# Compression network's first layer: float32 products replaced by split f32r products that stand between the last values' products

## The chip, the cores and the metric

The kernel runs on one core of one Trainium2 chip. The metric is the device time of one launch in microseconds (us). Before the change it is 1224.7 us, the median of three runs (1224.31, 1224.70, 1227.16). A launch has five in-order instruction streams: TensorE (PE, matrix products, with its weight loads shown apart as PEld), VectorE (DVE), ScalarE (ACT), GpSimd (POOL) and SyncE (SP, which here only issues DMAs). They run beside each other and hand work over by semaphores: an instruction that waits for a semaphore holds up all that is queued behind it on its own engine.

## The reference, cut to what matters

The program is one decoder layer over 1024 tokens of width 1024: projections, three families of attention heads, an output projection and a feed-forward network. The change touches one small part, the compression network of the first family. Keys and values of 64 columns are cut into 63 overlapping blocks of 32 tokens, a position term is added, and each block of 2048 numbers goes through a two-layer network:

```python
def nsa_compress(kv, pos, w1, b1, w2):
    nc = (s - NSA_CMP_LEN) // NSA_CMP_STRIDE + 1          # 63 blocks
    idx = jnp.arange(nc)[:, None] * NSA_CMP_STRIDE + jnp.arange(NSA_CMP_LEN)[None]
    blocks = (kv[:, idx] + pos).reshape(b, nc, NSA_CMP_LEN * d)
    return jax.nn.silu(blocks @ w1 + b1) @ w2
```

It runs twice, for keys and for values. `blocks @ w1` is a 63 x 2048 by 2048 x 256 product.

## The kernel before, in words

Most products of this kernel are made in f32r, a format that keeps fewer bits of a float32 number. To keep the accuracy, an operand is cut into a high part (ACT copies it to f32r) and a low part (DVE subtracts the high part from the number), and high times high, high times low and low times high are summed in PSUM.

The stage around the change stands between 50 and 140 us, in `mixers`, and its order is written out by hand for each engine. The names that matter:

- `values(t)`, t = 0 to 7, on PE: the value projections of 128 tokens, eight steps k of six products each, 262 columns wide. `values_keep(t)` on ACT takes the result out of PSUM.
- The table products (L1035, L1036) stand between `values(6)` and `values(7)`. They fill PSUM banks 4 to 7. DVE copies them out (L1437, L1438, semaphore `tab_copied`).
- `compressed(h)` on ACT lays out keys and values for the blocks. DVE then adds the position term, 16 instructions for the keys and 16 for the values (L1433), into `blk`.
- `phi_hidden(c)`, c = 0 to 7, on PE (L1012): the first layer, in plain float32, after `values(7)`. The weights are stationary, the 63 block columns move. It writes PSUM bank 4 and so waits for `tab_copied` once.
- `piece(s)` (L997): a quarter of a projection's half, six products 512 columns wide, which needs weights that `cut_hi(n)` (ACT) and `cut_lo(n)` (DVE) have cut into two parts, in buffers `wH` and `wL` of three places each (`W_ITEMS`). Pieces 32 to 35 follow `phi_hidden`.
- The silu on `hid` (DVE L1451, ACT L1267, DVE L1455 to L1459, semaphore `silu_step`) runs beside these four pieces. PE then makes the second layer (L1045, L1047) and goes on with pieces 36 to 40.
- `half_keep(8)`, `cut_hi(10)`, `query_hi(0)` on ACT, `half_scale(8)` on POOL and `cut_lo(10)`, `query_lo(0)` on DVE (L1468) make the first queries. SP spreads them by four DMAs (L819), and the first scores on PE (L1079) wait for these.
- `half_hi_cut(h)` on ACT (L1225, L1226) and `half_lo(h)` on DVE (L1399, L1400), for h = 2, 3, 6, 7, cut keys into two parts, in before right after `values_keep(7)`, beside `phi_hidden`.

From piece 36 on a planner sets the order of all engines. Its costs and due times are not touched, so the order from there is the same.

Of the kernel before, what the change touches and what calls it, by code (L numbers as in the profile page):

```python
# [494 lines left out]
def mixers(nc, core, x_rows, w_first, w_tiles, w_values, ln_pre, cmp, rel_bias, onehot, sinks, grp_g, w_out, ln_post, ln_ffn_pre, tables, keep):  # L495
# [16 lines left out]
    NPHI = 8  # L512

    with ExitStack() as st:
# [23 lines left out]
        with ExitStack() as early:  # L538
            hid, sig = sb("hid", [P, 4, NC_CMP], F32, early), sb("sig", [P, 4, NC_CMP], F32, early)
        with ExitStack() as early:  # L540
            rows_sb = sb("rows_sb", [P, 4, S], F32, early)
# [6 lines left out]
        with ExitStack() as early:  # L548
            blk = sb("blk", [P, 2, 16, NC_CMP], F32, early)
            sb("under_blk", [P, 2560], F32, early)  # L550
            mask_raw = sb("mask_raw", [P, 2, P], F32, early)
            ones = sb("ones", [P, P], F32, early)
# [12 lines left out]
        with ExitStack() as early:  # L565
            gain = sb("gain", [P, KT], F32, early)
            w2s = sb("w2", [P, 2, 2, HD], F32, early)
            poss = sb("pos", [P, 2, 16], F32, early)
# [49 lines left out]
        first_loads = [("wf", i) for i in range(FIRST_TILES)] + [("wv", k) for k in range(KT)] + [("w", 4)] + [("phi", c) for c in range(NPHI)]  # L618
# [15 lines left out]
        def wait_emptied(eng, kind, i):  # L634
            if kind == "wf":
                eng.wait_ge(wL_done, 2 * i + 2)
            elif kind == "wv":
                eng.wait_ge(wL_done, KT + i + 1)
            elif kind == "w":
                eng.wait_ge(wL_done, KT + 2 * i + 2)  # L640
            else:
                eng.wait_ge(phi_done, i + 1)
# [122 lines left out]
        def cuts_before(n):  # L765
            return n if n < KT else KT + n
# [4 lines left out]
        def sp_program(sp, o):  # L771
# [71 lines left out]
            def load_out(k):  # L843
                if k < RING:
                    sp.wait_ge(arg_ready, len(stick_rows))
                    sp.wait_ge(wL_done, KT + 2 * NTT)
# [68 lines left out]
        def pe_program(pe, o):  # L915
# [51 lines left out]
            def values(t):  # L967
# [12 lines left out]
                ins.then_inc(v_done, 1)  # L980

            def piece(s):
                h, n = s // 4, item_of(s)
                hf, q, bank = h % 2, s % 4, half_bank(h)
                pe.wait_ge(wL_done, KT + n + 1)
# [15 lines left out]
            def phi_hidden(c):  # L1001

                i = c // 4
                if c == 0:
                    pe.wait_ge(tab_copied, 2)
                wait_loaded(pe, "phi", c)
                pe.wait_ge(blk_done, i + 1)
                w = slot("phi", c).rearrange("p (kt m) -> p kt m", m=256)
                for k in range(4):
                    for a in range(2):  # L1010
                        kt = 4 * (c % 4) + k
                        ins = pe.matmul(ps[:, 4, (2 * i + a) * 64:(2 * i + a) * 64 + NC_CMP],  # L1012
                                        w[:, k, a * P:(a + 1) * P], blk[:, i, kt, :],
                                        start=(c == 0 and k == 0 and a == 0), stop=(kt == 15), skip_group_check=True)
                ins.then_inc(phi_done, 1)
# [13 lines left out]
            for t in range(1, NT - 1):  # L1029
                values(t)  # L1030
# [126 lines left out]
        def act_program(act, o):  # L1157
# [33 lines left out]
            def cut_hi(n):  # L1191
                if n == 0:
                    act.wait_ge(consts_in, 16)
                else:
                    wait_loaded(act, "wf" if n < KT else "w", n // 2)
                before = n - W_ITEMS
                if before >= KT:
# [58 lines left out]
            for n in range(KT, FIRST_ITEMS - 1):  # L1256
                cut_hi(n)
# [4 lines left out]
            for t in range(5, NT):  # L1262
                values_keep(t)
            for h in (2, 3, 6, 7):
                half_hi_cut(h)
            act.wait_ge(silu_step, 1)
            act.activation(sig[:], hid[:], ACT.Exp, scale=-1.0).then_inc(e_done, 1)  # L1267
            half_keep(EARLY)
# [23 lines left out]
            def stick_exp(q):  # L1292
# [7 lines left out]
                else:  # L1300
                    act.wait_ge(phi_done, NPHI)
# [66 lines left out]
        def dve_program(dve, o):  # L1368
# [25 lines left out]

            def half_lo(h):
# [30 lines left out]
            for n in range(KT, FIRST_ITEMS - 1):  # L1426
                cut_lo(n)
            for i_, src in ((0, kc2), (1, vc2)):
                if i_ == 0:
                    dve.wait_ge(small_in, 16 * 6)  # L1430
                    dve.wait_ge(early_kept, scale_kept_at + 2)
                for kt in range(16):
                    ins = dve.tensor_scalar(blk[:, i_, kt, :], src[:, 2 * kt:2 * kt + 16 * (NC_CMP - 1) + 1:16],  # L1433
                                            poss[:, i_, kt:kt + 1], None, ALU.add)
                ins.then_inc(blk_done, 1)
            dve.wait_ge(pe_set, tab_at)
            dve.tensor_copy(tf[:], ps[0:4, 4:7, :].rearrange("p a b -> p (a b)")[:, 0:FULL_T]).then_inc(tab_copied, 1)  # L1437
            dve.tensor_copy(tsw[:], ps[0:8, 7, 1:1 + SWA_T]).then_inc(tab_copied, 1)  # L1438
            dve.wait_ge(gate_exp, NT)
# [6 lines left out]
            for h in (2, 3, 6, 7):  # L1446
                half_lo(h)
            dve.wait_ge(tab_out, 32)
            dve.wait_ge(phi_done, NPHI)
            for q in range(4):  # L1450
                ins = dve.tensor_scalar(hid[:, q, :], ps[:, 4, 64 * q:64 * q + NC_CMP], b1s[:, q // 2, q % 2:q % 2 + 1],  # L1451
                                        None, ALU.add)
            ins.then_inc(silu_step, 1)
            dve.wait_ge(e_done, 1)
# [4 lines left out]
            dve.tensor_tensor(hid[:], hid[:], sig[:], ALU.mult).then_inc(silu_step, 1)  # L1459
            cut_lo(FIRST_ITEMS - 1)  # L1460
# [1416 lines left out]
```

## Time and profile before

| | before |
|---|---|
| median of three runs | 1224.7 us |
| profiled execution | 1224.95 us |
| its span, first to last instruction | 1223.1 us |
| PE busy | 1205.3 us |
| DVE busy | 860.3 us |
| ACT busy | 609.1 us |
| `phi_hidden` on PE | 102.54 to 116.83 us |

The profiled execution is 1.85 us longer than its span. It is 0.25 us above the median, so it stands for the three runs. A row of the timeline gives the start, the duration and the number of instructions that were merged. A matmul's duration includes its passage through the pipeline: matmuls overlap, and what one costs in a stream is the distance from start to start.

### The profile page before, as it was taken

How to read it: one execution, taken by the hardware profiler on the slowest of the kernel's cores; microseconds unless marked ns; L12 is line 12 of the kernel's file. 1: busy time of each engine (PE TensorE's matmuls, PEld its weight loads, DVE VectorE, ACT ScalarE, POOL GpSimd, SP SyncE). 2: the span in 40 equal slices, each digit the busy share in tenths (PEclk: the TensorE clock that was granted, in tenths of full speed). 3: DMA queues.
4: the chain of work that ended last, by engine and by line, in shares of the span. 5: the costliest groups of instructions: out<-in, count | busy, mean ns of one | idle time of the engine just before them, and what ended most of it. 6: DMA issues, size and time to landing. Idle time of an engine off the chain costs nothing.

```text
span 1223.1 us, 18751 instructions
## 1 busy us (share of the span) xinstructions
PE 1205.3 (99%) x6586; PEld 1036.8 (85%) x6586; DVE 860.3 (70%) x1638; ACT 609.1 (50%) x1172; POOL 180.0 (15%) x153
## 2 busy tenths in 40 slices
PE   9999999999999999999999999999999999999997
PEld 7899788888999999888888888888888888888886
DVE  6423797968779765547966765756657568887888
ACT  5442787757677755434743333333333345544443
POOL 5230211111100000111001112201122021000014
PEclk9999999999999999999999999999999999999999
DMA  7303511137733000323213323133231356643443
GB/s 246 123 1 122 121 43 45 40 108 174 177 105 100 24 19 18 103 87 121 87 44 112 129 86 121 66 115 129 87 129 60 139 198 225 240 161 115 153 175 138
DMA packets 66834, 137.13 MB, mean 112 GB/s; under 512 B 8552, under 2 KB 27248, under 8 KB 66741
## 3 DMA queue, kind: packets, MB, share of 16 engines
q1 hardware_dynamic: 66596, 135.67, 34.7%
q8 instruction: 53, 0.87, 0.3%
q14 instruction: 41, 0.33, 0.1%
q10 hardware_dynamic: 144, 0.26, 0.1%
HBM read 90.52 MB, written 28.60 MB: 97 GB/s over the span
## 4 chain that ended last, share of the span: by engine, by line
PE 79%; DVE 9%; issue 4%; ACT 4%; DMA 3%; SPq 1%; POOL 0%; DVEq 0%; POOLq 0%; ACTq 0%
PE ps L2548 32%; PE ps L2578 14%; PE ps L1134 8%; PE ps L2492 4%; PE ps L1114 4%; PE ps L978 4%; PE ps L997 3%; PE ps L923 2%; PE ps L1079 2%; PE ps L1087 2%; PE ps L1012 1%; DVE ring L1515 1%; DMA m_qs<-m_qn 1%; PE ps L1145 1%; DVE m_rows_sb L1522 1%
## 5 line engine op out<-in xcount | busy, mean ns | idle before, releaser
L2548 PE MATMUL ps<-f_topH,f_W 128*128 128x512 f32 x704 | 220.7, 389 | 0.8 <-DVE f_W L2339 0.8
L2548 PEld LDWEIGHTS ps<-f_topH,f_W 128*128 128x128 f32 x704 | 132.1, 188 | 28.7 <-DVE f_W L2339 1.3
L2339 DVE TENSOR_TENSOR f_W<-f_scr,f_W 128x512 fp32r<-128x512 f32 (+1 forms) x128 | 89.8, 704 | 86.9 <-ACT f_W L2102 86.8
L2548 PE MATMUL ps<-f_topL,f_W 128*128 128x512 f32 x352 | 136.9, 389 | 0.0
L1134 PE MATMUL ps<-V,m_tw 128*128 128x66 f32 (+1 forms) x1056 | 127.8, 272 | 0.1
L2578 PE MATMUL ps<-f_headH,f_W 128*128 128x512 f32 x408 | 127.4, 389 | 0.5 <-DVE QT L2372 0.5
L1134 PEld LDWEIGHTS ps<-V,m_tw 128*128 128x128 f32 x1056 | 125.2, 192 | 2.6 <-DVE m_mix_n L1565 1.3
L2548 PE MATMUL ps<-f_headH,f_W 128*128 128x512 f32 x352 | 114.7, 390 | 0.0
L2102 ACT CAST f_W<-f_scr 128x512 fp32r<-128x512 f32 (+1 forms) x128 | 77.6, 610 | 30.0 <-PE ps L2578 15.7
L2578 PEld LDWEIGHTS ps<-f_headH,f_W 128*128 128x128 f32 x408 | 76.6, 188 | 16.7 <-issue 0.9
L2339 DVE TENSOR_TENSOR f_W<-ring,f_W 128x512 fp32r<-128x512 f32 x60 | 59.6, 1006 | 33.4 <-ACT f_W L2102 33.3
L2578 PE MATMUL ps<-f_headL,f_W 128*128 128x512 f32 x204 | 79.4, 389 | 0.0
L2548 PEld LDWEIGHTS ps<-f_topL,f_W 128*128 128x128 f32 x352 | 66.1, 188 | 13.7
L2548 PEld LDWEIGHTS ps<-f_headH,f_W 128*128 128x128 f32 x352 | 66.1, 188 | 13.7
L1320 ACT COPY m_tw<-ps 128x512 f32<-128x512 f32 (+1 forms) x104 | 57.7, 570 | 34.5 <-PE ps L1134 22.5
L2548 PE MATMUL ps<-f_headL,f_W 128*128 128x512 f32 x176 | 68.5, 389 | 0.0
L2578 PE MATMUL ps<-f_b22H,f_W 128*128 128x512 f32 x208 | 65.2, 389 | 0.0
L2492 PE MATMUL ps<-o_w,o_mH 128*128 128x512 f32 x224 | 60.5, 392 | 0.0
L997 PE MATMUL ps<-m_hH,m_wH 128*128 128x512 f32 x144 | 59.4, 413 | 0.7 <-ACT QT L1217 0.7
L2548 PE MATMUL ps<-f_b22H,f_W 128*128 128x512 f32 x176 | 57.7, 389 | 0.0
L2372 DVE TENSOR_TENSOR QT<-ps,QT 128x512 f32<-128x512 f32 x68 | 46.7, 686 | 15.7 <-PE ps L2578 15.7
L997 PE MATMUL ps<-m_hH,m_wL 128*128 128x512 f32 x144 | 56.6, 393 | 0.0
(283 smaller groups left out, 2644.0 us busy)
## 6 DMA issues: line engine op xcount, KB each, us to landing
act_pairs<-QT SPq DMA_DIRECT2D x77, 256.0 KB, 4.2
m_qs<-m_qn SPq DMA_DIRECT2D x128, 128.0 KB, 2.4
ring<-in_ffn_w_up SPq DMA_DIRECT2D x22, 512.0 KB, 3.7
f_stage<-act_pairs SPq DMA_DIRECT2D x40, 256.0 KB, 3.5
ring<-in_ffn_w_gate SPq DMA_DIRECT2D x19, 512.0 KB, 4.5
f_scr<-act_pairs SPq DMA_DIRECT2D x37, 256.0 KB, 3.3
ring<-in_ffn_w_down SPq DMA_DIRECT2D x11, 512.0 KB, 5.4
f_pair_up<-in_ffn_w_down SPq DMA_DIRECT2D x11, 512.0 KB, 6.8
```

The costliest lines, as they stand in the source:

```text
L923: return pe.matmul(ps[:, h, :], w[:, k % W_ITEMS, (h // 2) * P:(h // 2 + 1) * P], a[:, k, half_cols(h)], start=first, stop=last)
L978: ins = pe.matmul(ps[:, b + a, 0:VW_HALF], h[:, k, tok], wv[:, w, k, a * VW_HALF:(a + 1) * VW_HALF], start=(k == 0 and h is hH and w == 0) ...
L997: ins = pe.matmul(ps[:, bank, :], w[:, n % W_ITEMS, cols], a[:, k, hf * HALF:(hf + 1) * HALF], start=(k == 0 and w is wH and a is hH), sto ...
L1114: ins = pe.transpose(ps[:, bank, i * P:(i + 1) * P], rows, ident[:])
L1134: ins = pe.matmul(ps[:, SUMS, wide * i:wide * (i + 1)], tw[:, t % W_SLOTS, P * i:P * i + P], v, start=(kb == 0 and i == 0), stop=(kb == jo ...
L1320: act.copy(out, src).then_inc(kept_by["act"], 1)
L2102: act.copy(slot_part(s, 0), source(s)).then_inc(hi_done, 1)
L2339: dve.tensor_tensor(slot_part(s, 1), source(s), slot_part(s, 0).bitcast(F32), ALU.subtract).then_inc(lo_done, 1)
L2372: dve.tensor_tensor(part, product_, part, ALU.add).then_inc(y_added, 1)
L2492: ins = pe.matmul(ps[:, 2 * (t % 2) + hf, :], m[:, t % 2, k, :], w[k][:, a, hf * HALF:(hf + 1) * HALF], start=(k == 0 and m is mH and a == ...
L2548: ins = pe.matmul(ps[:, bank, :], whole[:, w, cols], halves[h][:, k0 + k, col:col + HALF], start=(begins and k == 0 and w == 0 and h == 0) ...
L2578: ins = pe.matmul(ps[:, bank, :], whole[:, w, k * P:(k + 1) * P], block(n)[h], start=(begins and k == 0 and w == 0 and h == 0), stop=(k == ...
```

## The change

The first layer is made in f32r. The blocks are cut into a high and a low part that lie side by side as 126 stationary columns, and the weights move, 256 columns of the high part and 256 of the low part over the same stationary columns. The result has 126 rows (63 of the high parts, 63 of the low parts) and 256 columns for keys and 256 for values. ACT copies it out (`hid_rows`), and four small products (`phi_turn`) with a folded identity add the two sets of rows and turn the result, so that it stands as before, now in bank 5.

The weights are cut like the others: 16 items of 512 columns, `phi_hi` on ACT and `phi_lo` on DVE, through the same three places of `wH` and `wL`. The 16 groups of four products stand between the steps k of `values(6)` and `values(7)`. The table products move ahead of `values(6)`. `cut_hi` and `cut_lo` of items 8 and 9 move behind the 16 items; the load of their tile moves behind the weights of the network. `half_hi_cut` and `half_lo` of h = 6, 7 move behind the silu.

```diff
+            def phi_hidden(m):
...
+                if m == 0:
                     pe.wait_ge(tab_copied, 2)
...
+                if m % 8 == 0:
+                    pe.wait_ge(blk_done, 3 * i + 3)
+                pe.wait_ge(wL_done, phi_cuts(m))
+                for k in range(2):
+                    for w in (wH, wL):
+                        ins = pe.matmul(ps[0:2 * NC_CMP, 4, 256 * i:256 * i + 256], blk[:, i, 2 * (m % 8) + k, :],
+                                        w[:, m % W_ITEMS, 256 * k:256 * k + 256], start=(m == 0 and k == 0 and w is wH),
+                                        stop=(m % 8 == 7 and k == 1 and w is wL), skip_group_check=True)
+                ins.then_inc(phi_done, 1)
+
+            def phi_turn():
+
+                pe.wait_ge(e_done, 1)
+                for q in range(4):
+                    ins = pe.matmul(ps[:, 5, 64 * q:64 * q + NC_CMP], hid_rows[:, q * P:(q + 1) * P], fold[:], start=(q == 0), stop=True,
+                                    skip_group_check=True)
                 ins.then_inc(phi_done, 1)
...
-            for t in range(1, NT - 1):
+            for t in range(1, NT - 2):
                 values(t)
...
-            values(NT - 1)
-            for c in range(NPHI):
-                phi_hidden(c)
+            values(NT - 2, {k: (k,) for k in range(KT)})
+            values(NT - 1, {0: (8, 9), 1: (10, 11), 2: (12,), 3: (13,), 4: (14,), 5: (15,)})
             for s in range(EARLY_PIECE, FIRST_PIECE):
                 piece(s)
+                if s == EARLY_PIECE:
+                    phi_turn()
...
+            def phi_hi(m):
+                wait_loaded(act, "phi", m // 2)
+                if m < W_ITEMS:
+                    act.wait_ge(first_done, KT - 1 + EARLY)
+                else:
+                    act.wait_ge(phi_done, m - W_ITEMS + 1)
+                act.copy(wH[:, m % W_ITEMS, :], phi_half(m)).then_inc(wH_done, 1)
...
+            act.wait_ge(phi_done, PHI_ITEMS)
+            act.copy(hid_rows[:], ps[0:2 * NC_CMP, 4, :]).then_inc(e_done, 1)
```

On DVE the stretch between the table of tokens and the silu shows the move best. The names: `m_blk` and `QT` hold the blocks, `m_wL` the low parts of weights, `m_tf` and `m_tsw` the copied tables, `m_KSb` the cut keys, `m_hid` the first layer's result. Before:

```order
L1392 TENSOR_TENSOR m_wL<-ring,m_wH 128x512 x2
L1433 TENSOR_SCALAR m_blk<-QT,m_pos 128x63 x32
L1437 COPY m_tf<-ps 4x1151
L1438 COPY m_tsw<-ps 8x383
L1440 TENSOR_SCALAR gate<-gate 128x96
```

Now, the same stretch of DVE:

```order
L1479 TENSOR_SCALAR QT<-QT,m_pos 128x63 x16
L1483 CAST m_blk<-QT 128x16x63
L1485 TENSOR_TENSOR m_blk<-QT,m_blk 128x16x63
L1479 TENSOR_SCALAR QT<-QT,m_pos 128x63 x16
L1483 CAST m_blk<-QT 128x16x63
L1485 TENSOR_TENSOR m_blk<-QT,m_blk 128x16x63
L1437 TENSOR_TENSOR m_wL<-ring,m_wH 128x512 x3
L1489 COPY m_tf<-ps 4x1151
L1490 COPY m_tsw<-ps 8x383
L1437 TENSOR_TENSOR m_wL<-ring,m_wH 128x512 x13
L1432 TENSOR_TENSOR m_wL<-ring,m_wH 128x512 x2
L1496 TENSOR_SCALAR gate<-gate 128x96
```

The two copies of the tables stand behind four more block instructions and three weight subtractions, and 15 weight subtractions follow them.

On PE, in the changed kernel, the tables and the first group of the layer stand like this (`m_oh_r`, `m_ext_r`: the tables' operands; `m_wv`: values' weights):

```order
L1053 MATMUL ps<-m_oh_r,m_ext_r 66x128
L1054 MATMUL ps<-m_oh_r,m_ext_r 66x384
L986 MATMUL ps<-m_wv,m_hH 128x262 [waits m_v_kept]
L986 MATMUL ps<-m_wv,m_hH 128x262 x3
L986 MATMUL ps<-m_wv,m_hL 128x262 x2
L1022 MATMUL ps<-m_wH,m_blk 126x256 [waits m_wL_done,m_blk_done,m_tab_copied]
L1022 MATMUL ps<-m_wL,m_blk 126x256
L1022 MATMUL ps<-m_wH,m_blk 126x256
L1022 MATMUL ps<-m_wL,m_blk 126x256
L986 MATMUL ps<-m_wv,m_hH 128x262 x4
L986 MATMUL ps<-m_wv,m_hL 128x262 x2
L1022 MATMUL ps<-m_wH,m_blk 126x256 [waits m_wL_done]
```

One step of `values(6)` stands between the tables and the wait for their copies; before, all of `values(7)` did.

On DVE behind the cuts of the projections, in the changed kernel (`m_sig`: the silu's factor, `m_KSa`: compressed keys, `m_qn`: queries):

```order
L1443 TENSOR_TENSOR m_KSb<-QT,m_KSb 64x512 [waits m_half_hi]
L1444 TENSOR_TENSOR m_KSb<-QT,m_KSb 64x512
L1507 TENSOR_SCALAR m_hid<-ps,m_b 128x63 [waits m_phi_done,m_tab_out]
L1507 TENSOR_SCALAR m_hid<-ps,m_b 128x63 x3
L1511 TENSOR_SCALAR m_sig<-m_sig 128x252 [waits m_e_done]
L1513 RECIPROCAL m_sig<-m_sig 128x252 [waits m_silu_step]
L1515 TENSOR_TENSOR m_hid<-m_hid,m_sig 128x252 [waits m_silu_step]
L1443 TENSOR_TENSOR m_KSb<-QT,m_KSb 64x512 [waits m_half_hi]
L1444 TENSOR_TENSOR m_KSb<-QT,m_KSb 64x512
L1443 TENSOR_TENSOR m_KSb<-QT,m_KSb 64x512 [waits m_half_hi]
L1444 TENSOR_TENSOR m_KSb<-QT,m_KSb 64x512
L1432 TENSOR_TENSOR m_wL<-ring,m_wH 128x512 [waits m_wH_done]
```

Two pairs of key subtractions that stood ahead of the silu now stand between it and `cut_lo(10)`, the compressed keys and the first queries, which come next.

## Rows read from the trace of the kernel before

**Rows 1.** The page: busy time of PE, and its granted clock in 40 slices
```profile
PE 1205.3 (99%) x6586; PEld 1036.8 (85%) x6586; DVE 860.3 (70%) x1638; ACT 609.1 (50%) x1172; POOL 180.0 (15%) x153
...
PEclk9999999999999999999999999999999999999999
```

**Rows 2.** Timeline of PE: start, duration, line, tiles, count, idle before it
```profile
90.12 0.65 PE L978 MATMUL ps<-m_wv,m_hH 128*128 128x262 f32 x4
...
95.98 0.68 PE L1035 MATMUL ps<-m_oh_r,m_ext_r 65*66 65x512 f32 x3
...
102.54 14.48 PE L1012 MATMUL ps<-m_blk,ring 128*128 128x63 f32 x128
116.83 0.48 PE L997 MATMUL ps<-m_hH,m_wH 128*128 128x512 f32 x1
...
122.49 0.44 PE L1045 MATMUL ps<-m_hid,m_w 128*64 128x63 f32 x4
...
123.09 0.50 PE L997 MATMUL ps<-m_hH,m_wH 128*128 128x512 f32 x1
...
130.34 0.33 PE L1079 MATMUL ps<-m_KSb,m_qs 128*128 128x128 f32 x1 [0.15 <-DMA m_qs<-m_qn]
...
136.17 0.38 PE L1079 MATMUL ps<-m_KSb,m_qs 128*128 128x256 f32 x1 [1.48 <-DMA m_qs<-m_qn]
```

**Rows 3.** Timeline of DVE, 40 to 130 us
```profile
55.28 1.23 DVE L1419 TENSOR_TENSOR m_diag<-ident,m_rs 128x1024 f32<-128x1024 f32 x1 [1.78 <-POOL m_rs L892]
...
56.50 0.19 DVE L1423 CAST m_ext_r<-m_ext 65x70 fp32r<-65x70 f32 x1
...
81.95 6.05 DVE L1433 TENSOR_SCALAR m_blk<-QT,m_pos 128x63 f32<-128x63 f32 x32 [11.23 <-ACT QT L1237]
96.88 1.34 DVE L1437 COPY m_tf<-ps 4x1151 f32<-4x1151 f32 x1 [8.87 <-PE ps L1036]
98.15 0.53 DVE L1438 COPY m_tsw<-ps 8x383 f32<-8x383 f32 x1
...
103.17 0.22 DVE L1442 CAST m_identr<-ident 128x128 fp32r<-128x128 f32 x1
...
117.12 0.85 DVE L1451 TENSOR_SCALAR m_hid<-ps,m_b 128x63 f32<-128x63 f32 x4 [6.74 <-PE ps L1012]
...
120.55 0.42 DVE L1459 TENSOR_TENSOR m_hid<-m_hid,m_sig 128x252 f32<-128x252 f32 x1
123.73 1.38 DVE L1392 TENSOR_TENSOR m_wL<-ring,m_wH 128x512 fp32r<-128x512 f32 x1 [2.76 <-ACT m_wH L1201]
...
125.39 0.76 DVE L1468 TENSOR_TENSOR m_qn<-QT,m_qn 128x256 fp32r<-128x256 f32 x2
126.86 0.69 DVE L1392 TENSOR_TENSOR m_wL<-ring,m_wH 128x512 fp32r<-128x512 f32 x1 [0.71 <-ACT m_wH L1201]
```

**Rows 4.** Timeline of ACT, 60 to 125 us
```profile
67.63 1.14 ACT L1201 CAST m_wH<-ring 128x512 fp32r<-128x512 f32 x2
...
81.23 0.62 ACT L1237 COPY QT<-QT 64x512 f32<-64x512 f32 x1
...
102.74 0.27 ACT L1185 ACTIVATE gate<-ps,m_neg_rs 128x12 f32<-128x12 f32 x1 [5.70 <-PE ps L978]
...
103.48 0.61 ACT L1225 CAST m_KSb<-QT 64x512 fp32r<-64x512 f32 x1
...
122.59 0.60 ACT L1217 ACTIVATE QT<-ps 128x512 f32<-128x512 f32 x1 [4.17 <-PE ps L997]
```

**Rows 5.** Timeline of POOL at the silu's end
```profile
123.27 1.30 POOL L899 TENSOR_TENSOR QT<-QT 128x512 f32<-128x512 f32 x1 [50.15 <-ACT QT L1217]
```

**Rows 6.** DMA issues: tile, queue, count, KB each, median us from issue to landing
```profile
ring<-in_nsa_phi_w SPq DMA_DIRECT2D x8, 512.0 KB, 4.8
```

**Rows 7.** Windows at the end: us, busy PE PEld DVE ACT POOL, PEclk, DMA, GB/s
```profile
1215.00:1216.00 1.00, 0.69 (x4) 0.23 (x2) 1.00 (x2) 0.70 (x3) 0.19 (x1) 1.00 0.55 221
...
1219.00:1220.00 1.00, 0.00 (x0) 0.00 (x0) 0.72 (x2) 0.00 (x0) 0.24 (x1) 0.65 0.94 389
```

More of the change, by code:

```diff
@@ L539, in mixers @@
             hid, sig = sb("hid", [P, 4, NC_CMP], F32, early), sb("sig", [P, 4, NC_CMP], F32, early)
+            hid_rows = sb("hid_rows", [2 * NC_CMP, HALF], F32, early)
         with ExitStack() as early:
@@ L965, in spread_scale, with values @@
                 ins.then_inc(pe_set, 1)
-            def values(t):
+            def values(t, between=None):
                 b, tok = 2 * (t % 2), slice(t * P, (t + 1) * P)
@@ L979, in values @@
                                             start=(k == 0 and h is hH and w == 0), stop=(k == KT - 1 and h is hL))
-                ins.then_inc(v_done, 1)
+                    if k == KT - 1:
+                        ins.then_inc(v_done, 1)
+                    for m in (between or {}).get(k, ()):
+                        phi_hidden(m)
             def piece(s):
@@ L999, in piece @@
                 ins.then_inc(piece_done, 1)
-            def phi_hidden(c):
-                i = c // 4
-                if c == 0:
+            def phi_hidden(m):
+                i = m // 8
+                if m == 0:
                     pe.wait_ge(tab_copied, 2)
[L1006 to L1014, printed above, removed]
+                if m % 8 == 0:
[12 more added lines that the diff above has]
+                                    skip_group_check=True)
                 ins.then_inc(phi_done, 1)
@@ L1196, in cut_hi @@
                 before = n - W_ITEMS
-                if before >= KT:
+                if KT <= n < KT + W_ITEMS:
+                    act.wait_ge(phi_done, max(m + 1 for m in range(PHI_ITEMS) if m % W_ITEMS == n % W_ITEMS))
+                elif before >= KT:
                     act.wait_ge(piece_done, pieces(item_ends(before) + 1))
@@ L1255, in act_program @@
             values_keep(1)
-            for n in range(KT, FIRST_ITEMS - 1):
-                cut_hi(n)
             values_keep(2)
@@ L1261, in act_program @@
                 values_keep(3 + h)
-            for t in range(5, NT):
-                values_keep(t)
-            for h in (2, 3, 6, 7):
+            for m in range(W_ITEMS):
+                phi_hi(m)
+            values_keep(5)
+            for m in range(W_ITEMS, 8 + W_ITEMS):
+                phi_hi(m)
+            values_keep(6)
+            for m in range(8 + W_ITEMS, PHI_ITEMS):
+                phi_hi(m)
+            for n in range(KT, FIRST_ITEMS - 1):
+                cut_hi(n)
+            values_keep(7)
+            act.wait_ge(phi_done, PHI_ITEMS)
+            act.copy(hid_rows[:], ps[0:2 * NC_CMP, 4, :]).then_inc(e_done, 1)
+            for h in (2, 3):
                 half_hi_cut(h)
@@ L1267, in act_program @@
             act.activation(sig[:], hid[:], ACT.Exp, scale=-1.0).then_inc(e_done, 1)
+            for h in (6, 7):
+                half_hi_cut(h)
             half_keep(EARLY)
@@ L1425, in dve_program @@
             dve.tensor_tensor(ext_r[32:64, :], ext[32:64, :], ext_r[32:64, :].bitcast(F32), ALU.subtract).then_inc(tab_ready, 1)
-            for n in range(KT, FIRST_ITEMS - 1):
-                cut_lo(n)
+            dve.tensor_tensor(fold[:], ident[0:2 * NC_CMP, 0:NC_CMP], ident[0:2 * NC_CMP, NC_CMP:2 * NC_CMP], ALU.add)
+            raw = QT[:, KT - 1, 0:16 * NC_CMP].rearrange("p (k c) -> p k c", c=NC_CMP)
             for i_, src in ((0, kc2), (1, vc2)):
@@ L1438, in dve_program @@
             dve.tensor_copy(tsw[:], ps[0:8, 7, 1:1 + SWA_T]).then_inc(tab_copied, 1)
+            for m in range(W_ITEMS, PHI_ITEMS):
+                phi_lo(m)
+            for n in range(KT, FIRST_ITEMS - 1):
+                cut_lo(n)
             dve.wait_ge(gate_exp, NT)
@@ L1459, in dve_program @@
             dve.tensor_tensor(hid[:], hid[:], sig[:], ALU.mult).then_inc(silu_step, 1)
+            for h in (6, 7):
+                half_lo(h)
             cut_lo(FIRST_ITEMS - 1)
```

46 lines of the change are left out of this document (31 added, 15 removed).

## The prediction

> **What bounds the kernel now.** I read the page first: PE is busy for 1205.3 of 1223.1 us, at the full granted clock in every slice [rows 1]. So the end moves with PE: what PE no longer has to do comes off the time, and what it is made to wait goes on top, unless a later wait takes it up. Then I read PE's timeline from 90 to 137 us [rows 2]. Between 90 and 130 us the reader is to see no idle time noted at all: `values(6)`, the tables, `values(7)`, the first layer, four pieces, the second layer, five pieces stand close behind each other, and only the scores at 130.34 and 136.17 us wait, for the DMAs of the queries (0.15 and 1.48 us). Last I read DVE, ACT and POOL over the same stretch [rows 3 to 5]: these show what the new waits on PE will be waiting for. DVE has large gaps there (11.23 us before the blocks, 8.87 before the tables' copies, 6.74 before `hid`), so the added cuts have room in sum. The question is whether they come in time, since each engine works in order.
>
> **What PE saves.** `phi_hidden` takes 102.54 to 116.83, 14.3 us: 128 records (two for each of 64 float32 products) of 0.112 us [rows 2]. The 64 new products have 256 columns. The nearest row is that of the values: eight steps of six products with 262 columns take 95.98 - 90.12 = 5.86 us, 0.73 a step and 0.122 a product [rows 2], so I take 0.12 each, 7.7 us; the bound below is the 0.112 of a float32 record (7.2), that above twice the value product (15.6), if 126 stationary columns load worse than 128, for which no row speaks. `phi_turn` is four float32 products, eight records of 0.112: 0.9 us. The saving is 14.3 - 7.7 - 0.9 = 5.7 us, if nothing waits.
>
> **First new wait: the tables' copies.** The first of the 16 groups waits for `tab_copied`. PE gets there early: `values(6)` would begin at 90.12, the tables take 102.54 - 95.98 - 5.86 = 0.7, one step 0.73, so PE stands there at 91.55. DVE begins the blocks at 81.95, when ACT has laid out the values (its last copy ends at 81.85) [rows 3, 4]; nothing on that path moves earlier. In front of the copies DVE now has, for keys and then for values: 16 additions at 6.05/32 = 0.19, 3.0 us; a cast of 1008 columns; a subtraction of 1008 columns, 1.2 by the 1.23 of 1024 columns [rows 3]. For the cast, the table copy (1.27 from start to start for 1151 columns from PSUM) gives 1.1, and the two small casts (0.19 for 70 columns, 0.22 for 128) give a slope of 0.5 ns a column and 0.66; I take 0.95, nearer the first, because it is the only wide one. With 0.2 for three hand-overs (an estimate from DVE's gap of 0.04 between dependent rows and the 0.09 by which an addition's 0.28 outlasts its pitch) one tensor costs 5.4, both 10.8. Three weight subtractions at 0.70 add 2.1 by the last of [rows 3], the two copies 98.68 - 96.88 = 1.8. 81.95 + 14.7 = 96.65: PE waits 5.1 us, with bounds of 4.5 and 5.5 from the two casts. The weights are no limit: ACT needs 0.57 an item [rows 4] and has three done long before.
>
> The Trainium skill (VectorE: DVE Perf Modes, the perf-mode tier table) says that single-source float32 operations on SBUF run at twice the rate and two-operand ones at the single rate. The small casts here agree (0.5 ns a column); by it alone the wait would be 4.5 and the time 1228.7.
>
> **Behind it.** From 96.7 PE has 15 steps of 0.73 and the 64 products left: 11.0 + 7.7 = 18.7, to 115.4, where the pieces began at 116.83 before. A group with its step takes 1.2 us, while ACT's cast, DVE's subtraction and their hand-overs take about 1.5 for an item three groups ahead, so these hide; in `values(7)` two groups stand in one step, and there I find a wait of at most 0.2. The second half of the weights is issued from about 97.4 on, 4.8 us each [rows 6]; its first group is due near 106, so it hides too, the last by about 1 us. Items 8 and 9 are cut while PE makes the last two steps.
>
> **Second new wait: the silu.** ACT can copy `hid_rows` only after `values_keep(7)`, which takes 0.74 [rows 4]; with 0.2 for the end of PE's pipeline and 0.55 for the copy it is out at 116.9. Piece 32 has then just ended (1.4 us a piece from 5.66/4 [rows 2]), so `phi_turn` waits about 0.15, and the four pieces end at 115.4 + 5.6 + 0.9 + 0.15 = 122.0, as before. But DVE reaches `hid` only behind `half_lo` of 2 and 3, which wait for ACT's cuts behind that copy: four copies of 0.62 to 119.4, then two subtractions of 0.70, 120.8. Before, `hid` to the end of the silu took 117.12 to 120.97, 3.85 us [rows 3]; so it ends at 124.7, and PE waits 2.8 us for it. Before, it was hidden by the four pieces with 1.5 us to spare.
>
> **Third: the first queries.** Behind the silu DVE now has `half_lo` of 6 and 7, 4 x 0.70 = 2.8 us, and `half_keep(8)` on ACT waits behind their casts. POOL's `half_scale(8)` falls into it: before, it overlapped `cut_lo(10)` by 0.84 us and stretched it from 0.69 to 1.38 [rows 3, 5]. Over 1.3 us that is 1.1. With `cut_lo(10)` (0.7) and the compressed keys (0.25) the first `query_lo` begins at 124.7 + 2.8 + 1.1 + 0.7 + 0.3 = 129.6, against 125.39 [rows 3]: 4.2 us later. From there to the scores the chain is the same (SP's four DMAs, their landing, 4.95 us), so the scores begin at 134.6 instead of 130.34. PE has the second layer and five pieces until 132.3 and waits 2.2 us.
>
> **Sum.** PE's account gives the same: waits of 5.1 + 0.15 + 2.8 + 2.2 less the 0.15 of before are 10.1, less the 5.7 saved: 4.4 us. I take 4.3. Behind the first scores PE, DVE and ACT all stand later by the same time and in the same order, the two waits for queries included, so nothing takes it up. The profiled execution took 1224.95 (span 1223.1 and 1.85 around it; the median is 1224.7): 1229.2 us. A measurement of this kernel can tell some 0.3%, 3.7 us, from no change; from the median that is 1228.4.
>
> **The rivals.**
>
> The clock falls in the first wait. After the last product of before, which ends near 1215.7, the granted clock is still full for some time and is at half (1.2 GHz) from about 1219.3, worked out from a mean of 0.65 over that microsecond [rows 7], so after 3.6 us without work. The new wait is 5.1 us, longer than that; the longest wait of PE in the rows is 1.48 us [rows 2]. At half clock the 18.7 us behind it run slower until it rises again; if that takes 2 to 6 us, PE loses 1 to 3 us, and the whole chain behind with it: 1230.2 to 1232.2. Against it: the tail is one case, and the fall there does not show that any gap of 5 us does it. The Trainium skill (TensorE: Matmul & The Clock Gate, "What's actually happening") states that the slow state is the default and that activity releases it; the trace agrees in its tail.
>
> Later stages take part of it up. The stretch from 136 to 180 us has small waits of DVE, ACT and PE for each other. If PE there had spare time that the shift fills, 1 to 3 us would go: 1226.2 to 1228.2. For it speak the 1.48 us at 136.17; against it, that this wait is for the same DMAs, which come equally later.
>
> Faster: PE's saving prevails. This needs the tables' copies to be out when PE comes to them, at 91.55, that is DVE's 14.7 us of work cut to under 10, and the second and third waits taken up later. Then 5.7 less some 2.8 for the silu come off: 1222.1, and 1219.3 with no wait at all. It decides at the copies: each microsecond that they are earlier than 96.65 gives one back. The order on DVE speaks against it.
>
> Slower still: products with 126 stationary columns cost twice as much. 64 of them at 0.24 add 7.7 us in the same place: 1237. I see no row for it.
>
> **How the numbers follow.** The forecast (full clock, nothing taken up, 1228.4 to 1229.9 by the cast's bounds and a few tenths of the hand-overs) has 0.43, the fall of the clock 0.26, the part taken up 0.20, faster 0.07, the costly products 0.04. Of the forecast's share a third may end just under 1228.4. Faster by over 0.3% (under 1221.0) therefore gets 0.06, slower 0.63, within it 0.31. The range is 1225.6 to 1232.4: it leaves out the faster case, the costly products and the ends of two others.
>
> **What would show it.** Right: one idle time of 4.5 to 5.5 us on PE near 92 us with DVE's table copy as its releaser, one of 2 to 3.5 us ahead of the second layer, released by the silu, one of about 2 ahead of the first scores, and scores near 134.6; the 64 products at about 0.12 us. The granted clock in the slices behind 92 us tells of the first rival. Wrong: no wait near 92 us, or scores before 131 us.

## The result: slower by 0.4%

| | median us | runs | ratio to before, 95% interval |
|---|---|---|---|
| before | 1224.31 | 11 | |
| the changed kernel | 1229.68 | 11 | 1.004 [1.003, 1.005] |

The changed kernel was timed twice more beside the kernel before: 1.0041 [1.0026, 1.0055] and 1.0031 [1.0017, 1.0044]. One of the 11 executions in the table took 3100.8 us, with PE busy for 3091.1 instead of 1203.5 us, and the ratio leaves it out. The profile after comes from the last of these timings (1231.21 us, span 1229.4). It shows a single execution, 2.7 us above the median of its group (1228.51); the one before was 0.6 above the 1224.31 of the table. In the profile after DVE begins the blocks at 81.93 us, before at 81.95 [rows 3], so times of this stretch compare without a shift.

The page after: busy time, and PE's granted clock in 40 slices.

```profile
PE 1203.5 (98%) x6530; PEld 1034.0 (84%) x6530; DVE 873.4 (71%) x1659; ACT 618.7 (50%) x1189; POOL 179.1 (15%) x153
...
PEclk9998999999999999999999999999999999999999
```

PE is busy for 1.8 us less than before, although the span grew by 6.3: PE waits more. One slice, 92 to 123 us, no longer has the full clock [rows 1].

PE's three longest rows of waits from 80 to 180 us: what waited, for whom, us in all, times, the longest.

```profile
PE ps L1022 <- DVE m_tsw L1490: 3.9, 1, 3.9
PE ps L1098 <- DMA m_qs<-m_qn: 3.5, 2, 2.0
PE ps L1064 <- DVE m_hid L1515: 2.6, 1, 2.6
```

The first and third rows have no counterpart before. The second was 0.15 and 1.48 [rows 2].

PE's timeline after.

```profile
91.29 0.40 PE L986 MATMUL ps<-m_wv,m_hL 128*128 128x262 f32 x2
95.63 0.58 PE L1022 MATMUL ps<-m_wH,m_blk 128*126 128x256 f32 x1 [3.94 <-DVE m_tsw L1490]
...
98.17 0.42 PE L1022 MATMUL ps<-m_wL,m_blk 128*126 128x256 f32 x1
98.38 0.42 PE L1022 MATMUL ps<-m_wH,m_blk 128*126 128x256 f32 x1
...
102.90 0.28 PE L1022 MATMUL ps<-m_wH,m_blk 128*126 128x256 f32 x1
...
103.36 0.65 PE L986 MATMUL ps<-m_wv,m_hH 128*128 128x262 f32 x4
...
116.72 0.40 PE L1008 MATMUL ps<-m_hH,m_wH 128*128 128x512 f32 x1
...
118.30 1.10 PE L1031 MATMUL ps<-m_fold,m_hid_rows 126*128 126x63 f32 x8
119.22 0.48 PE L1008 MATMUL ps<-m_hH,m_wH 128*128 128x512 f32 x1
...
126.14 0.44 PE L1064 MATMUL ps<-m_hid,m_w 128*64 128x63 f32 x4 [2.55 <-DVE m_hid L1515]
...
135.90 0.33 PE L1098 MATMUL ps<-m_KSb,m_qs 128*128 128x128 f32 x1 [2.03 <-DMA m_qs<-m_qn]
...
141.70 0.39 PE L1098 MATMUL ps<-m_KSb,m_qs 128*128 128x256 f32 x1 [1.44 <-DMA m_qs<-m_qn]
```

The 64 products (L1022) stand 0.21 us apart near 98 us and 0.12 apart near 103, where four of them take 0.46 us. The windows tell why (length, PE busy, PEld, DVE, ACT, POOL, granted clock, DMA):

```profile
92.00:94.00 2.00, 0.00 (x0) 0.00 (x0) 2.00 (x5) 0.00 (x0) 0.00 (x0) 1.00 0.00 0
94.00:96.00 2.00, 0.37 (x1) 0.38 (x2) 1.57 (x2) 0.00 (x0) 0.00 (x0) 0.53 0.00 0
...
98.00:100.00 2.00, 2.00 (x11) 2.00 (x11) 0.52 (x2) 0.62 (x1) 0.00 (x0) 0.50 0.74 234
100.00:102.00 2.00, 2.00 (x15) 2.00 (x15) 0.57 (x2) 0.62 (x1) 0.00 (x0) 0.76 0.56 217
```

PE stands still, the clock falls to half (1.2 GHz) during the wait, and stays there for 5.3 us of work behind it (95.63 to near 100.95).

DVE's timeline after, the rows that PE waits for.

```profile
81.93 3.08 DVE L1479 TENSOR_SCALAR QT<-QT,m_pos 128x63 f32<-128x63 f32 x16 [24.75 <-ACT QT L1266]
85.04 0.69 DVE L1483 CAST m_blk<-QT 128x1008 fp32r<-128x1008 f32 x1
85.76 1.21 DVE L1485 TENSOR_TENSOR m_blk<-QT,m_blk 128x1008 fp32r<-128x1008 f32 x1
...
90.84 1.21 DVE L1485 TENSOR_TENSOR m_blk<-QT,m_blk 128x1008 fp32r<-128x1008 f32 x1
91.97 1.89 DVE L1437 TENSOR_TENSOR m_wL<-ring,m_wH 128x512 fp32r<-128x512 f32 x3
93.77 1.34 DVE L1489 COPY m_tf<-ps 4x1151 f32<-4x1151 f32 x1
95.04 0.53 DVE L1490 COPY m_tsw<-ps 8x383 f32<-8x383 f32 x1
...
119.41 0.68 DVE L1443 TENSOR_TENSOR m_KSb<-QT,m_KSb 64x512 fp32r<-64x512 f32 x1 [1.56 <-ACT m_KSb L1255]
...
122.25 0.85 DVE L1507 TENSOR_SCALAR m_hid<-ps,m_b 128x63 f32<-128x63 f32 x4
...
125.67 0.42 DVE L1515 TENSOR_TENSOR m_hid<-m_hid,m_sig 128x252 f32<-128x252 f32 x1
...
126.82 1.69 DVE L1444 TENSOR_TENSOR m_KSb<-QT,m_KSb 64x512 fp32r<-64x512 f32 x1
...
130.93 0.76 DVE L1526 TENSOR_TENSOR m_qn<-QT,m_qn 128x256 fp32r<-128x256 f32 x2
```

All three hold-ups can be read off: the copies of the tables begin at 93.77, behind 11.8 us of blocks and weights, and end at 95.6; `hid` begins only at 122.25, behind the low parts of the keys, though PE ended `phi_turn` near 119.2; and the first `query_lo` stands at 130.93, against 125.39 [rows 3].

From the blocks to the first scores it is 53.97 us (81.93 to 135.90), against 48.39 (81.95 to 130.34) [rows 2, 3]: 5.6 more. Behind the scores the span has 1093.5 us, before 1092.8. So the trace accounts for the 6.3 us by which this span is longer; the medians of the three timings grew by 3.2 to 5.4 us.

### The profile page after: what moved, and what is told of

The parts are those of the page before. It is cut to its first block, busy times and chain, and to the rows that moved or that the text cites. A ratio compares the mean times of both kernels' runs of the same rounds, so it can differ in the third digit from the quotient of the medians.

```text
span 3099.0 us, 18687 instructions
## 1 busy us (share of the span) xinstructions
PE 3091.1 (100%) x6530; PEld 2089.1 (67%) x6530; DVE 859.0 (28%) x1659; ACT 633.1 (20%) x1189; POOL 172.7 (6%) x153
## 4 chain that ended last, share of the span: by engine, by line
PE 100%; issue 0%; POOL 0%; DVEq 0%; POOLq 0%; DVE 0%; ACT 0%
PE ps L2606 36%; PE ps L2636 18%; PE ps L1153 10%; PE ps L1008 8%; PE ps L2550 6%; PE ps L1133 5%; PE ps L986 4%; PE ps L931 4%; PE ps L1106 3%; PE ps L1098 3%; PE ps L1164 1%; PE ps L1022 1%; PE ps L2540 1%; PE ps L1122 1%; PE ps L1039 0%
## 5 line engine op out<-in xcount | busy, mean ns | idle before, releaser
L2606 PE MATMUL ps<-f_topH,f_W 128*128 128x512 f32 x704 | 506.3, 828 | 0.0
L2606 PEld LDWEIGHTS ps<-f_topH,f_W 128*128 128x128 f32 x704 | 247.8, 352 | 170.6 <-issue 170.6
L1153 PEld LDWEIGHTS ps<-V,m_tw 128*128 128x128 f32 x1056 | 322.6, 444 | 7.4 <-issue 3.2
L1153 PE MATMUL ps<-V,m_tw 128*128 128x66 f32 (+1 forms) x1056 | 310.7, 454 | 0.0
L2636 PE MATMUL ps<-f_headH,f_W 128*128 128x512 f32 x408 | 292.2, 828 | 0.0
L2606 PE MATMUL ps<-f_topL,f_W 128*128 128x512 f32 x352 | 291.4, 828 | 0.0
L2606 PE MATMUL ps<-f_headH,f_W 128*128 128x512 f32 x352 | 259.7, 829 | 0.0
L2636 PEld LDWEIGHTS ps<-f_headH,f_W 128*128 128x128 f32 x408 | 143.9, 353 | 99.5 <-issue 98.6
L2606 PEld LDWEIGHTS ps<-f_headH,f_W 128*128 128x128 f32 x352 | 123.5, 351 | 85.7 <-issue 85.4
L2636 PE MATMUL ps<-f_headL,f_W 128*128 128x512 f32 x204 | 169.5, 831 | 0.0
L2636 PE MATMUL ps<-f_b22H,f_W 128*128 128x512 f32 x208 | 150.1, 829 | 0.0
L2606 PE MATMUL ps<-f_headL,f_W 128*128 128x512 f32 x176 | 146.1, 830 | 0.0
L2606 PE MATMUL ps<-f_b22H,f_W 128*128 128x512 f32 x176 | 130.6, 829 | 0.0
L1008 PE MATMUL ps<-m_hL,m_wH 128*128 128x512 f32 x144 | 118.9, 826 | 0.0
```

The costliest lines, as they stand in the source:

```text
L1008: ins = pe.matmul(ps[:, bank, :], w[:, n % W_ITEMS, cols], a[:, k, hf * HALF:(hf + 1) * HALF], start=(k == 0 and w is wH and a is hH), sto ...
L1153: ins = pe.matmul(ps[:, SUMS, wide * i:wide * (i + 1)], tw[:, t % W_SLOTS, P * i:P * i + P], v, start=(kb == 0 and i == 0), stop=(kb == jo ...
L2606: ins = pe.matmul(ps[:, bank, :], whole[:, w, cols], halves[h][:, k0 + k, col:col + HALF], start=(begins and k == 0 and w == 0 and h == 0) ...
L2636: ins = pe.matmul(ps[:, bank, :], whole[:, w, k * P:(k + 1) * P], block(n)[h], start=(begins and k == 0 and w == 0 and h == 0), stop=(k == ...
```

## The experiments

All are edits of the changed kernel. "Stretch" is the time from DVE's first block addition to the first scores in the profiled execution; the beginning of that execution drops out of it. It was 53.97 and 54.92 us in two executions of the unedited kernel. The three groups ran on three chips; the ratio to the kernel before on the same chip compares them.

| | median us | ratio, 95% interval | stretch |
|---|---|---|---|
| before, on the three chips | 1224.67, 1226.7, 1225.27 | | 48.39 |
| again (unedited) | 1229.24 | 1.0041 [1.0026, 1.0055] | 54.92 |
| late | 1223.69 | 0.9991 [0.9978, 1.0005] | 47.75 |
| silu_first | 1227.86 | 1.0025 [1.0011, 1.004] | 51.19 |
| warm | 1229.19 | 1.004 [1.0026, 1.0053] | 52.40 |
| turn_early | 1224.81 | 0.9998 [0.9984, 1.0011] | 49.74 |
| turn_warm | 1225.67 | 0.9996 [0.9984, 1.0009] | 48.16 |
| turn_late | 1220.89 | 0.9956 [0.9939, 0.9972] | 44.18 |
| copies_first | 1226.29 | 0.9998 [0.9988, 1.0008] | 49.28 |
| unedited2 | 1228.51 | 1.0031 [1.0017, 1.0044] | 53.97 |
| turn_early2 | 1225.95 | 1.0 [0.9986, 1.0013] | 48.92 |
| turn_fill | 1224.56 | 1.0004 [0.999, 1.0019] | 47.42 |
| turn_copies | 1221.98 | 0.9969 [0.9958, 0.9981] | 45.09 |

What is won or lost in the stretch arrives at the end: in 11 of the 13 traces, that of the kernel before among them, the span behind the first scores is 1091.3 to 1093.5 us, and 1094.6 and 1095.8 in `turn_copies` and `turn_warm`, where the clock fell behind the second wait for queries. But a trace is one execution: those of `again` and `unedited2` took 2.5 and 2.7 us more than the medians of their runs, so medians differ by less than stretches do.

**again**, the changed kernel unedited, as the measure for the next three.

> The changed kernel once more, unedited, for a profile of an ordinary execution. By the theory of three waits (tables' copies, silu, first queries): PE idle for 4.5 to 5.5 us near 92 us, 2 to 3.5 us ahead of the second layer, about 2 us ahead of the first scores, which start near 134.6 us; products of the first layer 0.12 us apart; time 1228 to 1231. By the rival that the clock falls in the first wait: granted clock below 1.00 in the slices from 95 us on, products there farther apart, and the scores 1 to 3 us later still. By the rival of costly products with 126 stationary columns: 0.24 us apart whatever the clock.

The time came out so, and the second wait; the three are 3.92, 2.55 and 3.04 us, so the first was shorter than expected. The signs of the first rival came too: the granted clock was 0.50 from 96 to 102 us. The third wait is longer than in `unedited2` because the queries took 5.95 us from `query_lo` (132.72) to the scores (138.67) instead of 4.97.

**late**: PE's order alone.

```diff
-            values(NT - 2, {k: (k,) for k in range(KT)})
-            values(NT - 1, {0: (8, 9), 1: (10, 11), 2: (12,), 3: (13,), 4: (14,), 5: (15,)})
+            values(NT - 2, {7: (0,)})
+            values(NT - 1, {0: (1, 2), 1: (3, 4), 2: (5, 6), 3: (7, 8), 4: (9, 10), 5: (11, 12, 13), 6: (14, 15)})
```

> Only PE's order is edited: the 16 groups begin behind the last step of values(6) instead of its first, two or three to a step of values(7). DVE and ACT keep their order. By the theory of three waits PE does seven steps in the time in which it stood, so the first wait (5.1 us) is gone, pieces begin near 110.8 us instead of 115.4, the other two waits stay, scores near 130 us: 1224.5 us, 4 to 5 less than the changed kernel, about as before. If the fall of the clock in that wait costs something too, 1 to 3 us more come off than the wait's length. If the products are the cost, or later stages set the time, it stays within 1 us of the changed kernel.

PE's timeline of it: the first wait and the half clock behind it are gone, the silu's wait stays. A window of PE (length, busy, clock, DMA) shows that the clock now falls behind that one.

```profile
96.63 0.28 PE L1022 MATMUL ps<-m_wH,m_blk 128*126 128x256 f32 x1
...
119.93 0.44 PE L1064 MATMUL ps<-m_hid,m_w 128*64 128x63 f32 x4 [2.29 <-DVE m_hid L1515]
...
129.65 0.33 PE L1098 MATMUL ps<-m_KSb,m_qs 128*128 128x128 f32 x1 [0.41 <-DMA m_qs<-m_qn]
```

```profile
122.00:124.00 2.00, 2.00 (x6) 0.50 0.00 0
```

5.5 us less than `again`, 0.8 better than expected. PE's order against DVE's copies decides whether the change costs anything: with 0.9991 [0.9978, 1.0005] the loss is gone, but no gain over the kernel before is shown. The work saved on PE pays once PE has something to do while DVE cuts the blocks.

**silu_first**: on DVE, the silu ahead of the keys' low parts; these go behind it, in pairs between the queries' cuts.

```diff
-            for h in (2, 3):
-                half_lo(h)
...
-            for h in (6, 7):
-                half_lo(h)
+            half_lo(2)
...
+                if (what, arg) == ("query_lo", 1):
+                    half_lo(3)
+                if (what, arg) == ("cut_lo", FIRST_ITEMS):
+                    half_lo(6)
+                    half_lo(7)
```

> Only DVE's order is edited: the silu stands ahead of the four key subtractions; that of h = 2 stands behind it, that of 3 behind the first two queries, those of 6 and 7 behind the next weight subtraction. By the theory of three waits the first wait stays (5.1 us), the silu's wait falls from 2.8 to under 0.5 us and the first queries start some 3.5 us earlier: 1225.5 to 1226.5 us at the same clock. If the waits behind the first are not on the path (only the first wait or the clock counts), it stays within 1 us of the changed kernel.

Only 1.4 us less, so the expectation was missed. PE's timeline of this kernel:

```profile
124.31 0.44 PE L1064 MATMUL ps<-m_hid,m_w 128*64 128x63 f32 x4
...
134.56 0.30 PE L1098 MATMUL ps<-m_KSb,m_qs 128*128 128x128 f32 x1 [2.56 <-issue]
```

and DVE's:

```profile
127.76 0.76 DVE L1523 TENSOR_TENSOR m_qn<-QT,m_qn 128x256 fp32r<-128x256 f32 x2
...
133.77 0.69 DVE L1444 TENSOR_TENSOR m_KSb<-QT,m_KSb 64x512 fp32r<-64x512 f32 x1
```

The silu's wait went and the queries came 4.6 us earlier, counted from the blocks (at 83.37 here: 44.39 us behind them, against 49.00 in `unedited2`), but the scores then waited for the last low part of the keys, which DVE ended at 134.46. Nothing is marked as their releaser ("issue"), so that is read from the two times.

**warm**: the first wait filled with products whose results nothing uses.

```diff
+                    if k == 0 and warm:
+                        pe.wait_ge(v_kept, t)
+                        for _ in range(warm):
+                            pe.matmul(ps[:, 2, :], hH[:, 0, 0:P], hH[:, 0, 0:HALF], start=True, stop=True)
...
-            values(NT - 2, {k: (k,) for k in range(KT)})
+            values(NT - 2, {k: (k,) for k in range(KT)}, warm=22)
```

> The first wait of PE is filled: 22 products of 512 columns, 0.227 us each, 5.0 us in all, into PSUM banks that nothing reads, between the first step of values(6) and the first group. Their results are used by nothing. The wait's length stays, so by the theory of waits alone the time is that of the changed kernel within 0.5 us. If the clock falls in the wait and this costs time, it stays full here, and the time drops by 1 to 3 us, to 1227 to 1228, with less spread between executions.

No time was won that these timings can tell (their intervals reach 1.7 us to either side), so the expected 1 to 3 us did not show. The windows of PE show where the half clock went, to the other side of the silu's wait of 2.55 us:

```profile
124.00:126.00 2.00, 0.00 (x0) 1.00 0.00 0
126.00:128.00 2.00, 1.60 (x10) 0.65 0.03 8
128.00:130.00 2.00, 2.00 (x6) 0.50 0.00 0
```

The run does not price the clock; for that the second wait had to go first.

**turn_early**: the copy of `hid_rows` ahead of `values_keep(7)`, `phi_turn` ahead of piece 32, on DVE the silu ahead of the keys' low parts, those of 6 and 7 behind `cut_lo(11)`; ACT's cuts of 3, 6 and 7 behind the sigmoid.

```diff
             values(NT - 1, {0: (8, 9), 1: (10, 11), 2: (12,), 3: (13,), 4: (14,), 5: (15,)})
+            phi_turn()
...
-                if s == EARLY_PIECE:
-                    phi_turn()
...
+            values_keep(7)
...
-            values_keep(7)
-            for h in (2, 3):
-                half_hi_cut(h)
+            half_hi_cut(2)
...
-            for h in (2, 3):
-                half_lo(h)
...
-            for h in (6, 7):
+            for h in (2, 3):
                 half_lo(h)
...
+                if (what, arg) == ("cut_lo", FIRST_ITEMS):
+                    half_lo(6)
+                    half_lo(7)
```

> The hidden rows' copy on ScalarE goes ahead of the keeping of values(7), phi_turn goes right behind the last values' products on TensorE, and VectorE takes silu first and the halves' low parts for the scores before the second cut. TensorE's first wait (for the tables' copies, 3.9 us in the unedited changed kernel) stays. My theory (three waits in a row, each with its own price): the wait for silu (2.6) goes, since the pieces now stand between phi_turn and the W products, and the wait for the queries before the scores (3.0) shrinks to 0 to 1: 3 to 5 us less than the unedited changed kernel, 1224.5 to 1226.5 us. Rival (the first wait and its clock carry all of the loss, the later waits are given back further on): no difference that can be measured, 1228.5 to 1229.5. Rival (as with silu first alone: the halves' low parts become the last one): 1227.5 to 1228.5.

As expected by its time. Its waits in the same stretch:

```profile
PE ps L1022 <- DVE m_tsw L1488: 3.9, 1, 3.9
PE ps L1097 <- DMA m_qs<-m_qn: 2.0, 2, 1.3
```

The silu's wait is gone, the scores wait 0.70 and 1.3 us, the first wait is untouched. Repeated beside the unedited kernel:

> The changed kernel without an edit, so that the next three are compared with it on the same chip: 1.003 to 1.0055 times the kernel before, about 1229 us where before takes 1224.5.

> The kernel with the hidden rows turned early, unedited, on the same chip as the changed one. If the second and third wait (2.6 and 3.0 us, of which 0.7 is left) are a loss that arrives at the end: 4 to 6 us less than the changed kernel. If the difference seen so far came from the chips: less than 2.

1225.95 against 1228.51: 2.6 us, between the two expectations. The intervals, up to 1.0013 and from 1.0017, don't overlap, so it is a gain. In the two traces it is more: the stretch is 5.0 us shorter and the span 7.0, so nothing of it is lost further on. But these two executions lie on opposite sides, 2.7 us above the median of `unedited2` and 1.8 below that of `turn_early2`, and the medians are the better measure of what the edit is worth.

**turn_warm**, and **turn_fill** with 17 products instead of 22: `turn_early` with the first wait filled as in `warm`.

> As the kernel with the hidden rows turned early, and TensorE fills its first wait with 22 products of 512 columns whose results nothing uses. With no second wait behind which the clock could fall instead, this prices the clock by itself: if the fall to half clock behind the first wait costs what the stretch to the end of the values was longer than the forecast (2.4 us), this is 1.5 to 2.5 us faster than the kernel with the hidden rows turned early, with a granted clock of 1.00 from 94 us to the pieces. If the clock costs nothing that arrives at the end: the same within 0.5 us.

> As turn_warm, but with 17 products of 512 columns whose results nothing uses instead of 22, so that they end with the tables' copies (22 ended 0.9 us after them). If the half clock behind the first wait costs the 2.5 us by which the two traces differ between the restart and the pieces, and this arrives at the end: 1.5 to 2.5 us less than turn_early2. If what the clock gives back here is lost again behind the scores' wait, as in the profiled execution of turn_warm: the same within 0.7.

PE's timeline of `turn_fill`:

```profile
91.77 4.01 PE L993 MATMUL ps<-m_hH 128*128 128x512 f32 x17
95.85 0.38 PE L1026 MATMUL ps<-m_wH,m_blk 128*126 128x256 f32 x1
...
114.64 1.07 PE L1035 MATMUL ps<-m_fold,m_hid_rows 126*128 126x63 f32 x8
```

From the restart to `phi_turn` it takes 18.79 us here and 18.64 in `turn_warm`, with the clock at 1.00 all through, against 21.11 and 20.29 in the two executions of the same kernel without filling. The half clock costs 1.5 to 2.5 us at this place. At the end the timing does not tell it from nothing: `turn_warm` 0.9 us slower than `turn_early`, which neither expectation had, and `turn_fill` 1.4 faster than `turn_early2` by the medians, but with ratios of 1.0004 and 1.0, whose intervals reach over 1.5 us to either side. In `turn_warm` the 22 products ended 0.9 us after the copies, and the clock fell once more behind the second wait for queries (1.71 us). The edits alone leave open how much of the clock's price arrives. The timed executions say more, since the mean granted clock of each is on record. Among the 211 executions of these twelve runs and of the kernel before on the three chips, each compared with the mean of its own kernel on its chip, an execution is 0.92 us longer (standard error 0.07) for each 0.001 that its mean clock is lower. 0.001 of 1225 us is 2.45 us at half clock, which takes 1.2 us from dense work, so by this estimate about three quarters of the price arrive. It is a comparison of executions and not an edit: whatever makes PE wait lowers the clock and lengthens the time together.

**copies_first**: on DVE alone, the tables' copies ahead of the values' blocks.

```diff
+            blocks_raw(0, kc2)
+            blocks_hi(0)
+            blocks_lo(0)
...
+            dve.wait_ge(blk_done, 3)
+            blocks_raw(1, vc2)
+            phi_lo(3)
+            blocks_hi(1)
+            phi_lo(4)
+            blocks_lo(1)
```

> Only VectorE's order: the tables' two copies right behind the keys' blocks and three low parts of the first layer's weights, the values' blocks after them. TensorE's order is the changed kernel's. If the first wait is the tables' copies held up by the raw copies and casts of the blocks, it shrinks from 3.9 to 0.5 to 1.5 us and the clock does not fall behind it: 1226 to 1227.5 us. If the wait is only moved to the values' blocks (TensorE then waits for them at the groups' middle, 2 us or more): 1228 to 1229.5.

PE's waits:

```profile
PE ps L1098 <- DMA m_qs<-m_qn: 3.5, 2, 2.0
PE ps L1064 <- DVE m_hid L1526: 2.6, 1, 2.6
PE ps L1022 <- DVE m_tsw L1495: 1.2, 1, 1.2
PE ps L1022 <- DVE m_wL L1437: 0.2, 1, 0.2
```

The first wait fell to 1.2, the clock did not fall behind it, and the values' blocks came in time. This shows that the wait was made by what stood ahead of the copies on DVE.

**turn_late** and **turn_copies**: `turn_early` with the edit of `late`, and with that of `copies_first`.

> As the kernel with the hidden rows turned early, and the groups of the compression network start at the end of values(6) and run through values(7), so that the first wait is gone too. My theory: the order of the groups alone was worth 5.5 us, the early turn 3 to 5 of its own: 1219 to 1221.5 us, faster than both kernels. Rival (the chain of VectorE from the blocks to the scores now sets the end, whatever TensorE's order): 1222.5 to 1224, as with the late groups alone.

> Turned early and the tables' copies ahead of the values' blocks: TensorE's order is the changed kernel's but for phi_turn, all three waits at about 1 us or less. If the prices add: 3 to 5 us less than turn_early2, 1220 to 1222 where before takes 1224.5. If the first wait's removal only moves the time to a later wait: within 1 us of turn_early2.

Both as expected. PE's waits in `turn_late`, 90 to 142 us:

```profile
PE ps L1097 <- DMA m_qs<-m_qn: 2.0, 2, 1.5
PE ps L1031 <- ACT m_hid_rows L1299: 0.6, 1, 0.6
```

Within these intervals the prices add. By the ratios, `late` is worth 0.5% of the time, `turn_early` 0.3 to 0.4, both together 0.75 to 0.85, by which execution of the unedited kernel they are measured against. `turn_late` beats the kernel before, 0.9956 [0.9939, 0.9972], about 5.4 us (3.4 to 7.5), and its stretch is 4.2 us shorter than before. The 5.7 that the forecast gave PE's saving if nothing waits lies within that, although `turn_late` still waits for 2.6 us between 90 and 142 us, the kernel before for 1.6.

## Why the prediction was right

The time was forecast at 1229.2 and came to 1229.68; the added 4.3 us lie in the measured interval (1.003 to 1.005 of 1224.31 is 3.7 to 6.1). The three waits stood where they were put, with the releasers named. Inside the sum two terms were off, in opposite directions, and the case that the forecast rested on, the full clock, did not come.

- **The saving on PE.** Four products take 0.46 us at the full clock (102.90 to 103.36), 0.115 each, forecast 0.12; `phi_turn` 0.92 (118.30 to 119.22), forecast 0.9. 126 stationary columns cost no more than the forecast, so that rival falls.
- **The first wait: mis-sized.** 5.1 us were forecast, with bounds of 4.5 and 5.5; it was 3.94. The term that failed is the cast, taken at 0.95 by the row from PSUM: it took 0.69, so the two small casts of [rows 3], whose slope gave 0.66, were the better row. The Trainium skill (VectorE: DVE Perf Modes, "The perf-mode tier table") has single-source float32 operations on SBUF at twice the rate of two-operand ones, and the trace agrees here: 0.69 for the cast, 1.21 for the subtraction of the same size. Two casts make 0.5 us. Another 0.3 is the three low parts of the weights, which took 1.8 us from start to start (91.97 to 93.77) instead of 2.1. Some 0.25 is hand-overs: the low parts of the weights start before the subtraction ahead of them has ended (91.97 against 90.84 + 1.21), where 0.2 were added for each tensor. PE restarted at 95.63 instead of 96.7; that it had come to the wait at 91.69 and not 91.55 is the last 0.1.
- **The clock: the forecast's case failed, the first rival came.** The forecast had the full clock. From the restart to the pieces it took 21.1 us (95.63 to 116.72) where 18.7 were worked out: 2.4 more, within the 1 to 3 of that rival. That this is the clock is shown by `turn_warm` and `turn_fill`, where the same work took 18.64 and 18.79 us at the full clock. The rival's 2 to 6 us at half clock rested on no row; here they were 5.3. Its time of 1230.2 to 1232.2 was not reached, because the wait itself was shorter. It had a chance of 0.26; in the traces the fall came behind each of the five first waits of 3.9 us.
- **The second wait.** 2.8 forecast, 2.55 measured. That it is the queue on DVE is shown by `silu_first`: with the silu ahead, no wait.
- **The third wait.** The first `query_lo` was put 14.2 us behind the last values' products (115.4 to 129.6) and stood there (116.72 to 130.93), POOL's stretch included: one subtraction took 1.69 instead of 0.69 under an operation of POOL of 1.31 us that began at 126.65. The wait was 2.03, forecast 2.2.
- **Nothing taken up later.** Behind the scores this trace has 0.7 us more than before, although the 0.5 us of the wait at L1103 are gone, so here the second rival falls. The trace of `again` has 1.4 less, and the traces of all kernels differ there by 2 us, so that it is not excluded for every execution.
- **The chances.** Slower was given 0.63, but its terms, two thirds of 0.43, 0.26 and 0.04, come to 0.59.

The scores came at 135.90 instead of 134.6: 2.4 for the clock less 1.1 for the restart. Together the account of this trace is 3.94 + 2.55 + 2.03 - 0.15 in waits, 2.4 for the clock, less 5.7 saved: 5.1 of the 5.6 by which the stretch grew; 0.5 is spread over small pieces. The forecast time was right partly by luck: two errors of 1.1 and 2.4 us pulled apart.

## What to carry to other kernels

Products that are saved on the bounding engine are worth their time only if the engine does not arrive early at what the others prepare: list, for each semaphore that the moved work now meets, what stands in front of the post on the posting engine. When several waits follow in a row, take each away alone and all together; here moving one queue (`silu_first`) gave most of the place to the next wait, while clearing both ends turned +0.4% into -0.4%. And a wait of a few us on TensorE has a price beyond its length when the clock falls in it, so count the work behind it at half speed as a case of its own.

## What the runs showed of the hardware

- PE's granted clock fell to half with the wait of 3.9 us in all five traces that have it, and in neither of the two where it was 1.2. In three of them (`again`, `unedited2`, `turn_early`) it fell before the wait ended, and the work up to `phi_turn` or the pieces took 21.1 us; in two (`silu_first`, `turn_early2`) it fell about 1 us after PE had restarted, and the same work took 20.3. At the full clock it took 18.7. Behind waits of 1.7 to 3.0 us it fell in some executions only: of two executions of the same kernel, one fell behind its third wait (3.04 us), the other (2.03) did not. The Trainium skill (TensorE: Matmul & The Clock Gate, "What's actually happening") has the slow state as the one that a lack of activity leads back to; these traces agree.
- Idle time that is taken away at one place can move the fall to a later wait: to the silu's in `warm` and `late` (2.55 and 2.29 us), to the second wait for queries in `turn_warm` and `turn_copies` (1.71 and 2.00). In `turn_fill`, `turn_late` and `copies_first` the clock stayed full from 90 to 180 us, in the last with waits of 2.55 and 2.02 us. Filling a wait with unused products has won nothing that could be measured in any of the three.
- Executions differ at one earlier place: the blocks begin at 80.9 to 82.2 us or at 83.4 to 84.1, whatever the kernel. In all five traces of the second sort the clock was reduced between 52 and 60 us, in none of the others. Two windows, first of `turn_late`, which began its blocks at 84.08:

```profile
52.00:56.00 4.00, 4.00 (x27) 0.76 0.61 231
56.00:60.00 4.00, 4.00 (x29) 0.82 0.02 5
```

then of the unedited kernel, which began them at 81.93 (same columns: PE, clock, DMA):

```profile
52.00:56.00 4.00, 4.00 (x35) 1.00 0.45 176
56.00:60.00 4.00, 4.00 (x30) 1.00 0.01 2
```

By these windows each of the five loses 1.7 us of full work there. This is a spread of 1.5 to 2 us between executions that no edit here caused, and a reason to compare stretches from a common mark rather than spans.
